# GpSimd sums the squares of the second FFN's norm, and two ones-products per group of tokens replace eight

**Trace summary.** The page is one execution under the profiler, slowest core; times in us unless marked ns, Lnnn a source line. Parts: engine busy times, 40 slices in busy tenths (PEclk is TensorE's granted clock), DMA queues, the critical chain, the costliest instruction groups (busy, mean ns, idle before and its releaser), DMA issues.

```text
span 1466.3 us, 23907 instructions; the slowest of 8 cores (1460.0 to 1466.3 us)
## 1 busy us (share of the span) xinstructions
PE 1433.1 (98%) x8317; PEld 786.0 (54%) x8317; DVE 620.9 (42%) x1191; ACT 392.5 (27%) x640; POOL 137.2 (9%) x214
## 2 busy tenths in 40 slices
PE   5999999999999999989999999999999999999998
PEld 2555555555555555545776555555555555555554
DVE  2536226223422585565665344473262262243235
ACT  5620110110011456556554222343101101101110
POOL 2010000000000055560000000000000000000000
PEclk9999999999999999999999999999999999999999
DMA  9743410321012331224111722215304204200014
GB/s 224 171 63 50 73 30 15 64 38 29 1 29 44 115 153 25 33 42 72 31 30 30 225 49 38 72 32 92 65 15 73 35 10 72 44 1 1 1 36 202
DMA packets 43764, 88.85 MB, mean 61 GB/s; under 512 B 25504, under 2 KB 27104, under 8 KB 42368
## 3 DMA queue, kind: packets, MB, share of 16 engines
q0 software_dynamic: 17936, 57.32, 21.8%
q1 hardware_dynamic: 25712, 30.01, 6.2%
HBM read 114.97 MB, written 18.38 MB: 91 GB/s over the span
## 4 chain that ended last, share of the span: by engine, by line
PE 94%; DVE 1%; issue 1%; ACT 1%; POOL 1%; DMA 1%; DVEq 0%; ACTq 0%; POOLq 0%
PE ps L497 44%; PE ps L558 21%; PE ps L999 4%; PE ps L1045 4%; PE ps L1066 4%; PE ps L1050 4%; PE ps L826 3%; PE ps L1009 2%; PE ps L917 1%; PE ps L958 1%; PE ps L440 1%; PE ps L762 1%; DMA X<-xin 1%; DVE hT L454 1%; PE ps L986 0%
## 5 line engine op out<-in xcount | busy, mean ns | idle before, releaser
L497 PE MATMUL ps<-hT,ring 128*128 128x448 bf16 (+1 forms) x3520 | 652.6, 348 | 4.2 <-DVE hT L454 3.9
L497 PEld LDWEIGHTS ps<-hT,ring 128*128 128x128 bf16 x3520 | 345.0, 98 | 309.8 <-issue 9.3
L511 DVE TENSOR_TENSOR Abuf<-ps,sl 128x448 bf16<-128x448 f32 (+1 forms) x220 | 134.0, 611 | 482.3 <-PE ps L497 463.5
L558 PE MATMUL ps<-Abuf,Wo 128*128 128x448 bf16 (+1 forms) x1760 | 330.9, 347 | 0.0
L510 ACT ACTIVATE sl<-ps 128x448 bf16<-128x448 f32 (+1 forms) x220 | 116.7, 533 | 728.0 <-PE ps L497 726.0
L558 PEld LDWEIGHTS ps<-Abuf,Wo 128*128 128x128 bf16 x1760 | 172.2, 98 | 151.1
L562 DVE SCALAR_TENSOR_TENSOR X<-ps,X 128x448 f32<-128x448 f32 (+1 forms) x320 | 195.5, 611 | 115.1 <-PE ps L558 113.4
L386 POOL DMA_DIRECT2D ring<-wst x71 | 38.0, 537 | 932.4 <-PE ps L497 609.1
L454 DVE SCALAR_TENSOR_TENSOR hT<-X,colv,rstd 128x448 bf16<-128x448 f32 (+1 forms) x120 | 77.5, 677 | 38.4 <-ACT rstd L451 38.4
L826 PE MATMUL ps<-hT,ring 128*128 128x448 bf16 (+1 forms) x320 | 65.3, 354 | 4.5 <-DVE ya L805 2.5
L999 PE MATMUL ps<-hT,ring 128*128 128x448 bf16 (+1 forms) x320 | 64.7, 346 | 1.9 <-ACT tg L1001 1.9
(11 more groups left out here) (101 smaller groups left out, 838.1 us busy)
## 6 DMA issues: line engine op xcount, KB each, us to landing
ring<-wst POOLq DMA_DIRECT2D x63, 512.0 KB, 5.8
Wo<-wo POOLq DMA_DIRECT2D x12, 768.0 KB, 10.3
xsp<-X SPq DMA_DIRECT2D x5, 1792.0 KB, 5.8
X<-xsp SPq DMA_DIRECT2D x5, 1792.0 KB, 17.7
X<-xin POOLq DMA_DIRECT2D x8, 896.0 KB, 30.6
y_out<-X SPq DMA_DIRECT2D x6, 896.0 KB, 3.8
ring<-wst POOLq DMA_DIRECT2D x8, 384.0 KB, 8.4
Wo<-wo POOLq DMA_DIRECT2D x4, 512.0 KB, 5.5
```

The costliest lines, as they stand in the source:

```text
L497: P.pe(lambda: T.matmul(ps[:, bks[x][half], 0:n], lhsT=w[:, kc, 128 * half:128 * half + 128], rhs=hT[:, kc, c0s[g]:c0s[g] + n], start=(kc ...
L511: P.dve(lambda: V.tensor_tensor(out=Abuf[:, jj, c0s[g]:c0s[g] + n], in0=ps[:, bu, 0:n], in1=slt[i][:, 0:n], op=ALU.mult), r=[bank[bu], r_s ...
L558: P.pe(lambda: T.matmul(ps[:, bk, 0:n], lhsT=Wo[b][:, jj, 128 * m:128 * m + 128], rhs=Abuf[:, jj, c0s[g]:c0s[g] + n], start=(jj == 0), sto ...
```

**Starting point.**

| what | value |
|---|---|
| time, median of 3 (lowest to highest) | 1465.07 us (1464.98 to 1467.54) |
| the profiled execution: its own time / span of its slowest core, core 5 | 1467.47 us / 1466.3 us |
| spans of all cores | 1460.0 to 1466.3 us |
| granted TensorE clock of the cores | 0.996 to 0.999 |
| TensorE busy | 1433.1 us (98%), 8317 matmuls |
| VectorE / ScalarE / GpSimd busy | 620.9 us (42%) / 392.5 us (27%) / 137.2 us (9%) |
| chain that ended last | TensorE 94%, of it the out projection's matmuls (line 1066) 4%, the ones-matmuls (line 440) 1% |

**Task.**

```python
def rmsnorm(x, g):
    y = x * lax.rsqrt(jnp.mean(x * x, axis=-1, keepdims=True) + EPS)
    return y * g

def half_swiglu(x, g, w_in, w_out):
    h = rmsnorm(x, g)
    gate, up = jnp.split(h @ w_in, 2, axis=-1)
    return x + 0.5 * ((jax.nn.silu(gate) * up) @ w_out)

x = x + (g_a * (ya @ w_pool_proj) + g_b * (yb @ w_attn_proj)) @ w_out
x = half_swiglu(x, norm_ffn2, ffn2_w_in, ffn2_w_out)     # D_MODEL 1024, D_FF 2816
```

**Patch.** The rest of the kernel stays. For this norm alone (`key == "n3"`), the square of chunk 0 issues nothing further. Those of chunks 1 to 6 each bring one GpSimd addition: a running sum in fp32 (`accL`), whose last result is written in bf16 (`accB` in even groups, `accM` in odd ones). After chunk 7 two ones-matmuls are queued as one entry, over the sum of chunks 0 to 6 and over the square of chunk 7. `accL` and `accM` lie where the buffers `sl` of the FFN are, and `accB` behind the mixer's buffers. In each step `tick(0)` ahead of `norm_sq` stands in place of `tick(2)` behind it.

```diff
+    mend = m0 + 8 * TM * 2 + 4 * KC * GW * 2
+    accB, e = at("accB", [128, GW], BF16, mend)
+    e = scr + NSQ * 2 * GW
+    accL, e = at("accL", [128, GW], F32, e)
+    accM, e = at("accM", [128, GW], BF16, e)
...
     def norm_sq(key, g, kc, lo, n, gcol, x=False):
...
-        lagq.append(mm)
+        if key != "n3":
+            lagq.append(mm)
+            return
+        ac, rac = accL, r_sl[0:2]
+        ab, rab = (accB, r_accB) if g % 2 == 0 else (accM, r_sl[2])
+        if kc == 0:
+            sqp[g] = (t, rt)
+        elif kc < KC - 1:
+            src, rsrc = (sqp[g][0], [sqp[g][1]]) if kc == 1 else (ac, rac)
+            dst, rdst = (ab, [rab]) if kc == KC - 2 else (ac, rac)
+            P.gps(lambda: G.tensor_tensor(out=dst[:, 0:n], in0=src[:, 0:n], in1=t[:, 0:n], op=ALU.add), r=rsrc + [rt], w=rdst,
+                  extra=ng_["sq"])
+        else:
+            def mm2():
+                P.pe(lambda: T.matmul(ps[:, sbk, 0:n], lhsT=cb[:, 0, :], rhs=ab[:, 0:n], start=True, stop=False),
+                     r=[rab, r_cb], w=[bank[sbk]])
+                P.pe(lambda: T.matmul(ps[:, sbk, 0:n], lhsT=cb[:, 0, :], rhs=t[:, 0:n], start=False, stop=True),
+                     r=[rt, r_cb], w=[bank[sbk]])
+                norm_fin(key, g, lo, n, gcol, sbk)
+            lagq.append(mm2)
...
             drain(1)
+            tick(0)
             norm_sq("n3", g, m, lo_, n, C_G3)
-            tick(2)
```

More of the change, by code:

```diff
@@ L319, in build @@
     r_sl = [R("sl%d" % i) for i in range(3)]
+    r_accB = R("accB")
     r_rst = [R("rst%d" % i) for i in range(2)]
@@ L426, in build @@
     ng_ = {"sq": ()}
+    sqp = {}
     def norm_sq(key, g, kc, lo, n, gcol, x=False):
```

**Predicted.** TensorE, busy without a gap through the out projection, was taken to bound the kernel where the change acts. 1465.07 - 5.3 for removed ones-matmuls + 0.2 for slips = 1460.0 us, range 1458.3 to 1463.8.

**Outcome.** New time over old: 0.9965, so close to no change.

The change makes the kernel faster by a third of a per cent: the ratio to the kernel before is 0.9965, with a 95% interval of 0.9955 to 0.9974. Run side by side, the medians are 1461.92 us (11 runs) and 1466.87 us for the kernel before (11 runs), which is 1.8 us above its median of 1465.07 us stated earlier. In some executions one die ran at a lower granted clock; the ratios leave them out (the medians without them are 1461.6 and 1466.8 us), and for the last experiment too few others remained for a ratio.

What follows compares the result with a forecast made beforehand.

Steps and rivals of the forecast that it cites:

- The term: TensorE's stream in the norm: 24 ones-matmuls removed at 448 tokens give 4.5 us, 6 at 320 about 0.8, together 5.3.
- The allowance: Group ends: the last square just fits, ready about 1.5 us after its product, wanted at 1.7; 0.2 us allowed in all.
- GpSimd keeps pace: Idle GpSimd takes the additions off the path: about 0.93 us each, against 1.51 us for a step without its ones-matmul.
- VectorE would not be slowed: VectorE beside GpSimd's additions: no slowdown expected, as its PSUM copies in the pooling stage never exceeded 626 ns.
- The counter-case: GpSimd's bf16 additions take 2.0 us: TensorE waits about 12 us over four group ends, near 1472 us; slower: chance 0.06.

Runs made afterwards that it cites:

- the last experiment: Changed kernel with a group's two ones-products issued one step later: out projection 58.3 or 58.4 us against 58.6; single executions 1459.97 and 1460.01 us.

**Why the prediction was right.**

The main cause of the outcome: 30 ones-matmuls left the stream of an engine that is busy without a gap, and their time left the kernel. From the first out-projection matmul to the last product of the second FFN it took 535.3 us before and 530.2 us after, 5.1 us less, and the kernel's ratio of 0.9965 is 5.1 us of 1466.9. With the GpSimd additions issued but all eight ones-products kept, the kernel took 0.9998 of the time before; with the two products kept and the additions left out (so that six of eight squares were missing from the norm) it took 0.9957. With the ones-products merely taken earlier in each step (`tick(0)` in place of `tick(2)`) and all eight kept, it took 1.0032. So the gain goes with the products, and the additions neither bring nor cost anything that the whole kernel's time resolves.

**What a product costs.** I took 0.19 us for one on 448 tokens, from the start of the product to the start of the next matmul, and not the 352 ns that its row gives, which overlaps its neighbours. That gave 5.3 us for 30 products (24 x 0.19 is 4.6 and not 4.5; with the unrounded 0.187 us it is 4.5). The kernel with the pair of products moved one step later, where nothing is waited for, has a stretch of 529.9 to 530.0 us against 535.3 before: 5.3 to 5.4 us. The term was right.

**What is lost again.** I allowed 0.2 us for slips at the group ends, without a sum behind it, on the reading that the last square would be ready about 1.5 us after its product and be wanted at 1.7. The change as built gives 5.1 us, so 0.2 us is what is lost. The trace shows it in the second product of a group, which takes 0.31 us instead of 0.19 behind group 1 and 0.25 us behind groups 2 and 3; moved one step later, it takes 0.19. Behind group 1 the square was ready at 1.68 us and not at 1.5: VectorE started on X 0.34 us after the product and not 0.2, since it was still scaling X into hT for the group before, which the additions had made longer. With the additions left out altogether the stretch is 530.0 us and every second product on 448 tokens takes 0.19 or 0.20 us, so the square is late because VectorE is. The allowance had the right size by luck: what used it up is the slower VectorE that I had ruled out.

**GpSimd keeps pace.** I took 0.93 us for an addition, from the fp32 additions of the pooling stage, against a step of 1.51 us. That was a mean over 335 to 463 columns; on 463 columns they took 0.96 us where nothing disturbed them. Here, on 448 columns, an addition takes 1.03 us, also with bf16 operands, which leaves a third of the step. That the pace matters is shown by the kernel with each addition issued twice, which took 1.0228 of the time before.

**The step that failed: VectorE would not be slowed.** I argued this from the copies out of PSUM in the pooling stage, which never exceeded 626 ns near GpSimd's additions. It was the wrong operation to look at. The hT operation, which scales X, has two operands in SBUF (X and the reciprocal root), and went from 677 to 857 ns on the mean of all 32 on 448 tokens, and to 926 ns on the 23 that start in the out projection or just behind it. The operation on X has one operand in PSUM and stayed at 622 ns. With the additions left out, hT was 676 ns again. This is how it looks in the kernel with the pair moved:

```profile
946.37 0.54 DVE L480 SCALAR_TENSOR_TENSOR hT<-X,colv,rstd 128x320 bf16<-128x320 f32 x1
946.43 1.37 POOL L461 TENSOR_TENSOR accM<-accL,sq 128x448 bf16<-128x448 f32 x1
...
951.20 1.03 POOL L461 TENSOR_TENSOR accL<-sq,sq 128x448 f32<-128x448 bf16 x1 [3.39 <-ACT sq L443]
951.29 1.42 DVE L480 SCALAR_TENSOR_TENSOR hT<-X,colv,rstd 128x448 bf16<-128x448 f32 x1
```

Whichever starts first keeps its length, and the other is longer by most of what is left of the first: the addition by 0.34 us where 0.48 us of hT were left, hT by 0.74 us where 0.94 us of the addition were left. The Trainium skill states this as a rule in "SBUF — State Buffer", section "Who interferes with whom": a VectorE instruction with two SBUF inputs contends with a GpSimd instruction that reads SBUF, and the one that comes second waits for the first; one with at most one SBUF input, outside certain fast modes, does not contend. The traces agree on which operation is lengthened, with 1.37 against 1.03 us for the addition and 1.42 against 0.68 us for hT; the lengthening is 0.14 to 0.20 us less than what was left of the first operation. The trace of the kernel before already had such a meeting, in the very stage that I looked at, with an addition of 1.26 us where the others of its form took 0.96:

```profile
603.90 0.62 DVE L782 SCALAR_TENSOR_TENSOR ya<-S,ub 128x448 bf16<-128x448 f32 x1 [1.71 <-POOL S L748]
604.07 1.26 POOL L743 TENSOR_TENSOR S<-ub 128x463 f32<-128x463 f32 x1
```

The failure cost little because VectorE had just enough room. Its two operations issue about 1.2 us of work in a step (0.54 us from X to hT, then 0.68), which would have left 0.3 us of a step of 1.51 us. In the steps of the changed kernel in which an addition runs, hT on 448 tokens took 0.96 to 1.02 us, and once a group was under way VectorE had no idle time left:

```profile
979.13 0.62 DVE L1094 SCALAR_TENSOR_TENSOR X<-ps,X 128x448 f32<-128x448 f32 x1
979.17 1.03 POOL L461 TENSOR_TENSOR accL<-accL,sq 128x448 f32<-128x448 f32 x1 [0.48 <-ACT sq L443]
979.67 1.01 DVE L480 SCALAR_TENSOR_TENSOR hT<-X,colv,rstd 128x448 bf16<-128x448 f32 x1
980.64 0.62 DVE L1094 SCALAR_TENSOR_TENSOR X<-ps,X 128x448 f32<-128x448 f32 x1
```

The operation on X overlaps the addition for nearly its whole length here and is not lengthened. The forecast's direction and size therefore stood, but on VectorE nothing was left over.

**The counter-case.** The strongest way to a slower kernel, additions of 2.0 us each, was priced at 12 us of waiting and a time near 1472 us. Issuing each addition twice makes this case, and it took 39 us more than the change as it stands. Of this 28 us are waiting, over five group ends and not four, since two additions took 2.4 us and not 2.0. Some 10 us more, by estimate, come from TensorE running at the lower of its two clock levels after each wait, for which I had no term.

**The absolute time.** I forecast 1460.0 us from a kernel before of 1465.07 us. It measured 1461.92 us beside a kernel before of 1466.87 us. The difference forecast is 5.1 us. Between these medians it is 5.0 us, and by the ratio 5.1 us. That 1460.0 us itself was missed by 1.9 us lies in the kernel before, of which I had only three times.

**What to carry to other kernels.**

On an engine that is busy without a gap, an instruction is worth its distance to the next start, here 0.19 us and not the 352 ns of its row, and this is what its removal returns. Before work is moved to an idle GpSimd, the VectorE operations beside it must be looked at by where their operands lie: here those with two inputs in SBUF lengthened, and those with one in PSUM did not. Pulling a consumer forward in a static order needs something else in the same change that takes its waits away: taking the ones-products earlier was all it needed to make this kernel slower by 0.3%, and together with the sum on GpSimd only 0.2 us was lost.

**What the runs showed of the hardware that I had not expected.**

- The price of contention depends on how much of the first operation is left when the second starts, and so on the length of the step: over the same 32 operations hT took 747 ns on the mean with a step of 1.70 us and 857 ns with one of 1.51 us.
- Of two operations that exclude each other either can be the one that waits: the same addition took 1.03 us where it came first and 1.37 us where hT did.
- A wait of 4 to 7 us on TensorE costs more than itself: after each of five such waits the granted clock was 0.50 for 3.0 to 5.0 us of matmuls, worth an estimated 2 us more per wait.
- A matmul whose operand is ready only as it is due loses time over one whose operand has been ready: the second product behind group 1 had its square 0.02 us before it was due and still came 0.12 us late.
